# Ending and beginning products by token tile, and eight weight places in the MLPs of a two-block transformer kernel

## The diff under test

The output products of the last groups of an MLP (of the last weight halves of a mixer) are ordered so that tile 0 is complete before tile 1's are made. The norm steps of both tiles, and the features of each tile, are put in one order (`BETWEEN`) on all engines; features are made per tile (128 columns instead of 256). `entry` begins the next stage row by row of features: tile 0 first, then tile 1, with the tokens as stationary operand and 256 weight columns as moving operand. In the MLPs this makes the first two groups (squared ReLU) or the first group (SwiGLU) with tokens in the rows; their results are transposed on TensorE (`turn_begun`). In the stick-breaking stage the first projection is now v0 instead of k0. Four further places for weight halves (SPARE) are used in the MLPs, and output products of the squared-ReLU MLP follow three groups later instead of one. PSUM banks are exchanged accordingly. The number of filler products is 18 per entry into an MLP and 2 per entry into an attention stage, where there were 15 and 4.

```diff
-S_ORDER = "k0 v0 q0 k1 v1 q1 k2 v2 q2 k3 v3 q3".split()
+S_ORDER = "v0 k0 q0 k1 v1 q1 k2 v2 q2 k3 v3 q3".split()
...
-BETWEEN = [int(c) for c in "0000101011011011"]
-BETWEEN_LAST = [int(c) for c in "0000101011111"]
-WARM = 15, 4, 14
-TAIL = 2
+BETWEEN = steps_of(
+    "sq.0.0 mx.0.0 sq.0.1 r0.0 mx.0.1 sq.1.0 ad.0.0 hs.0.0 ad.0.1 hs.0.1 mx.1.0 r1.0 xn.0.0 sq.1.1 r0.1 xn.0.1 fe.0.0 "
+    "mx.1.1 fe.0.1 ad.1.0 fe.0.2 ad.1.1 fe.0.3 hs.1.0 fe.0.4 hs.1.1 fe.0.5 r1.1 fe.0.6 xn.1.0 fe.0.7 xn.1.1 "
+    "fe.1.0 fe.1.1 fe.1.2 fe.1.3 fe.1.4 fe.1.5 fe.1.6 fe.1.7")
+BETWEEN_LAST = steps_of("sq.0.0 mx.0.0 sq.0.1 r0.0 mx.0.1 sq.1.0 ad.0.0 ad.0.1 mx.1.0 sq.1.1 r0.1 mx.1.1 ad.1.0 ad.1.1")
+WARM = {0: 14, 1: 18, 2: 2, 3: 18, 4: 2, 5: 18}
 
...
+        MLP = {2: ("relu2", 16, 2, 3), 4: ("swiglu", 11, 1, 1), 6: ("swiglu", 11, 1, 1)}
+
         def mlp_tiles(r, ups, down, n):
-            for g in range(n + 1):
+            lag = MLP[r][3]
+            for g in range(n + lag):
                 if g < n:
                     for i, (w, c0) in enumerate(ups):
                         w_cols(("up", r, g, i), w, c0 + 256 * g, 256)
-                if g >= 1:
-                    w_rows(("out", r, g - 1), down, 2 * (g - 1), 2, 0, 1024)
+                if g >= lag:
+                    w_rows(("out", r, g - lag), down, 2 * (g - lag), 2, 0, 1024)
...
+        SLOTS = [(WH[:, i, :], WL[:, i, :]) for i in range(4)]
+        PAIR = {0: (WH[:, 0:2, :], WL[:, 0:2, :])}
+        for j in range(2):
+            spare = [SPARE[:, 2 * (1 - j) + i, :].rearrange("p (s c) -> p s c", s=2) for i in range(2)]
+            SLOTS += [(spare[0][:, i, :], spare[1][:, i, :]) for i in range(2)]
+            PAIR[4 + 2 * j] = spare[0], spare[1]
...
+        slot, held_by, before = [], {}, []
+        for n in range(NHALF):
+            r = next((r for r, (a, b) in MLP_AT.items() if a <= n < b), None)
+            if r is None:
+                end = min(a for a, _ in MLP_AT.values() if a > n)
+                slot.append((n - end) % 4)
+            else:
+                a, b = MLP_AT[r]
+                head = (0, 1, 4, 5, 2, 3, 6, 7, 4, 5)[:8 + (b - a) % 8]
+                slot.append(head[n - a] if n - a < len(head) else (n - b) % 8)
+            before.append(held_by.get(slot[n]))
+            held_by[slot[n]] = n
...
-        TURN = [0 if r == 1 else 4 for r in range(6)]
-        LAST_OUT |= {2: half_of(("out", 2, 15), 1), 4: half_of(("out", 4, 10), 1), 6: half_of(("out", 6, 10), 1)}
+        SUMS = [0, 4, 0, 0, 4, 4, 0]
+        TURN = [4, 0, 4, 4, 0, 0]
...
+            def entry(r, first):
+
+                x = target[r]
+
+                def turn(c, k):
+                    b, o = TURN[r] + k % 4, 256 * (k // 4) + 128 * c
+                    pe.wait_ge(*xn_done(r, c, k // 4))
+                    pe.wait_ge(*emptied[b])
+                    e.transpose(PS[:, b, o:o + 128], XN[:, c, 128 * k:128 * k + 128], idn).then_inc(*turned.step((r, c, k)))
+                    emptied[b] = ulo[r, x, c, k]
+
+                keep_warm(WARM[r], TURN[r] + 3)
+                for k in range(4):
+                    turn(0, k)
+                for c in range(2):
+                    for k in range(8):
+                        if k < 4:
+                            turn(c, k + 4)
+                        pe.wait_ge(*ulo[r, x, c, k])
+                        first(c, k)
+                        if c == 0 and k == 5:
+                            for j in range(4):
+                                turn(1, j)
+                if r == 4:
+                    for b in range(4):
+                        emptied[TURN[4] + b] = ulo[4, "u", 4 + b]
+
+            def first_rows(n, banks, uh, ul, off):
+
+                def first(c, k):
+                    wh, wl = both(n + k // 4)
+                    if k == 0:
+                        pe.wait_ge(*emptied[banks[c]])
+                    if k % 4 == 0:
+                        pe.wait_ge(*LO[n + k // 4])
+                    t = slice(off + 128 * c, off + 128 * c + 128)
+                    ins = mm3(PS[:, banks[c], 0:256], uh[:, k, t], ul[:, k, t], wh[:, k % 4, :], wl[:, k % 4, :], k == 0, k == 7)
+                    if c == 1 and k % 4 == 3:
+                        ins.then_inc(s_half, 1)
+                return first
+
+            def first_up(r):
+
+                n = half_of(("up", r, 0, 0))
+                pairs = pair_of(n), pair_of(n + 2)
+
+                def first(c, k):
+                    t = slice(16 + 128 * c, 144 + 128 * c)
+                    for i, (wh, wl) in enumerate(pairs):
+                        b = SUMS[r - 1] + 2 * c + i
+                        if k == 0:
+                            pe.wait_ge(*LO[n + 2 * i])
+                            pe.wait_ge(*LO[n + 2 * i + 1])
+                            pe.wait_ge(*emptied[b])
+                        ins = mm3(PS[:, b, 0:256], UH[:, k, t], UL[:, k, t], wh[:, :, k, :], wl[:, :, k, :], k == 0, k == 7)
+                        if k == 7:
+                            emptied[b] = f_2[r, "t", c]
+                            if c == 1:
+                                ins.then_inc(s_half, 2)
+                            elif i == 1:
+                                ins.then_inc(*first_p.step((r, 0)))
+                return first
...
             def out_last(r, ns, ks, ready):
 
...
+                h = len(ns) // 2
+                parts = [range(0, h), range(h, len(ns))]
+                turns = [(0, 0, parts[0]), (0, 1, parts[0]), (0, 0, parts[1]), (0, 1, parts[1]), (1, 0, range(len(ns))), (1, 1, range(len(ns)))]
+                for c, m, part in turns:
+                    for i in part:
+                        pe.wait_ge(*LO[ns[i]])
+                        pe.wait_ge(*ready[i])
+                        last = i == len(ns) - 1
+                        ins = out_part(r, ns[i], ks[i], c, m, False, last)
+                        if (c, m) == (1, 1):
+                            ins.then_inc(s_half, 1)
+                        elif last:
                             ins.then_inc(*summed.step((r, c, m)))
                 for b in range(4):
                     emptied[SUMS[r] + b] = mixed[b // 2][r, b % 2]
 
...
+            def mlp(r):
+                kind, count, begun, lag = MLP[r]
                 nb = 1 if kind == "relu2" else 2
...
+                ub = SUMS[r - 1]
+                ready = [ulo[r - 1, "u", 1, k] for k in range(8)]
+
+                def turn_begun():
+                    for g in range(begun):
+                        b = ub + 2 + g
+                        pe.wait_ge(*f_2[r, "t", 1])
+                        for c in range(2):
+                            for j in range(2):
+                                o = 256 * g + 128 * j
+                                ins = e.transpose(PS[:, b, 256 * j + 128 * c:256 * j + 128 * c + 128], FB[:, c, 1, o:o + 128], idn)
+                        ins.then_inc(*f_t.step((r, g)))
+                        emptied[b] = f_lo[r, g]
+
+                tail = []
+                for g in range(begun, count + lag):
                     if g < count:
                         for i in range(nb):
...
+                            b = ub + ((g - begun) * nb + i) % 4
                             for m in range(2):
                                 up(half_of(("up", r, g, i), m), b, 256 * m, 16, UH, UL, ready)
                             emptied[b] = f_1[r, g] if nb == 2 and i == 0 else f_2[r, g]
...
+                            if g == begun and i == 0:
+                                turn_begun()
+                    if g >= lag:
+                        p = g - lag
+                        for j in range(2):
+                            n, k = half_of(("out", r, p), j), 2 * (p % 4) + j
+                            if p < count - 2:
+                                out_half(r, n, k, f_lo[r, p], p == 0 and j == 0)
+                            else:
+                                tail.append((n, k, f_lo[r, p]))
+                out_last(r, *zip(*tail))
+
...
-
-            u2 = [ulo[2, "u", k] for k in range(8)]
+            entry(1, first_up(2))
+            mlp(2)
+            entry(2, first_rows(half_of(("aqkv", 0)), (0, 1), UH, UL, 16))
+            emptied[0], emptied[1] = dp_a[0, 0], dp_a[0, 1]
+
...
-            features(3)
-            mlp(4, 3)
-            features(4)
+            entry(3, first_up(4))
+            mlp(4)
+            entry(4, first_rows(half_of(("bqkv", 0)), (6, 7), MH, ML, 0))
...
-                    act(half_view(WH, n_), half_src(n_), ACT.Copy).then_inc(s_hi, 1)
+                    if before[n_] is not None:
+                        ac.wait_ge(s_half, before[n_] + 1)
+                    if spare_free.get(n_):
+                        ac.wait_ge(*spare_free[n_])
+                    act(hi_of(n_), half_src(n_), ACT.Copy).then_inc(s_hi, 1)
...
+                def sq(c, i):
+                    ac.wait_ge(*sum_done(r, c, i))
```

(105 more changed lines are left out.)

269 lines of the change are left out of this document (116 added, 153 removed).

## The program it belongs to

```python
u = rms_norm(h, norm_mix_pre[l])
proj = u @ w_in[l]
...
h = h + rms_norm(mix, norm_mix_post[l])
u = rms_norm(h, norm_mlp_pre[l])
f = jnp.square(jax.nn.relu(u @ w_up[l])) @ w_down[l]
h = h + rms_norm(f, norm_mlp_post[l])
...
def swiglu(h, w_gate_up, w_down):
    gate, up = jnp.split(h @ w_gate_up, 2, axis=-1)
    return (jax.nn.silu(gate) * up) @ w_down
...
    x = x + rms_norm_2(m, mix_post_g[layer])
    f = swiglu(rms_norm_2(x, ffn_pre_g[layer]), ffn_w_gate_up[layer], ffn_w_down[layer])
    x = x + rms_norm_2(f, ffn_post_g[layer])
```

## Where the time went without the edit

| what | us |
|---|---|
| median of 3 runs | 1132.24 (1125.76 to 1132.62) |
| the profiled execution | 1129.53 |
| span of its trace | 1127.7 |
| TensorE products busy, share | 1068.8, 95% |
| VectorE busy, share | 635.2, 56% |
| ScalarE busy, share | 566.0, 50% |
| GpSimd busy, share | 173.8, 15% |
| mean granted TensorE clock | 0.977 of full |

### One profiled run, no edit

The page is one execution under the profiler, slowest core; times in us unless marked ns, Lnnn a source line. Parts: engine busy times, 40 slices in busy tenths (PEclk is TensorE's granted clock), DMA queues, the critical chain, the costliest instruction groups (busy, mean ns, idle before and its releaser), DMA issues.

```text
span 1127.7 us, 17817 instructions
## 1 busy us (share of the span) xinstructions
PE 1068.8 (95%) x7471; PEld 972.7 (86%) x7471; DVE 635.2 (56%) x906; ACT 566.0 (50%) x965; POOL 173.8 (15%) x134
## 2 busy tenths in 40 slices
PE   6997989999999999988889999999999999999997
PEld 5987978888899998987669999998999878999997
DVE  4696932476555556058865555556533446554554
ACT  6753253355445456554345444445676666444443
POOL 1040001010000001966441000000332220000000
PEclk9998997999999999999899999999999999999999
DMA  8332200064565654533234556555343334556551
GB/s 257 113 112 75 74 3 1 1 205 143 176 207 172 215 171 150 185 115 112 76 121 148 189 171 209 189 170 186 116 146 113 113 112 134 190 181 196 192 174 73
DMA packets 114975, 160.42 MB, mean 142 GB/s; under 512 B 3776, under 2 KB 99136, under 8 KB 114896
## 3 DMA queue, kind: packets, MB, share of 16 engines
q1 hardware_dynamic: 114896, 159.29, 43.6%
HBM read 158.23 MB, written 1.05 MB: 141 GB/s over the span
## 4 chain that ended last, share of the span: by engine, by line
PE 85%; DVE 7%; ACT 4%; issue 2%; POOL 1%; DMA 0%; SPq 0%; DVEq 0%; POOLq 0%; ACTq 0%
PE PS L588 23%; PE PS L590 23%; PE PS L589 23%; ACT SCR L1236 3%; PE PS L829 1%; PE PS L615 1%; DVE SCR L2107 1%; PE PS L834 1%; PE PS L1197 1%; DVE H L1685 1%; PE PS L1220 1%; PE PS L1121 1%; PE PS L1208 1%; POOL SM L2182 1%; PE PS L981 1%
## 5 line engine op out<-in xcount | busy, mean ns | idle before, releaser
L1638 DVE TENSOR_TENSOR WL<-RAW,WH 128x1024 fp32r<-128x1024 f32 (+1 forms) x243 | 301.0, 1247 | 217.6 <-ACT WH L1236 217.4
L1236 ACT ACTIVATE WH<-RAW 128x1024 fp32r<-128x1024 f32 (+1 forms) x291 | 304.1, 1054 | 220.4 <-PE PS L590 220.1
L588 PE MATMUL PS<-UH,WH 128*128 128x256 f32 (+2 forms) x1160 | 327.8, 283 | 2.7 <-DVE WL L1638 1.3
L590 PE MATMUL PS<-UH,WL 128*128 128x256 f32 (+2 forms) x1160 | 327.4, 282 | 0.0
L589 PE MATMUL PS<-UL,WH 128*128 128x256 f32 (+2 forms) x1160 | 327.3, 282 | 0.0
L588 PEld LDWEIGHTS PS<-UH,WH 128*128 128x128 f32 (+1 forms) x1160 | 218.4, 188 | 5.4 <-issue 2.2
L589 PEld LDWEIGHTS PS<-UL,WH 128*128 128x128 f32 (+1 forms) x1160 | 217.7, 188 | 1.7
L590 PEld LDWEIGHTS PS<-UH,WL 128*128 128x128 f32 (+1 forms) x1160 | 218.6, 188 | 0.5
L588 PE MATMUL PS<-WH,MH 128*128 128x512 f32 (+1 forms) x464 | 177.8, 383 | 5.2 <-DVE ML L2113 3.0
L589 PE MATMUL PS<-WL,MH 128*128 128x512 f32 (+1 forms) x464 | 175.4, 378 | 0.0
L590 PE MATMUL PS<-WH,ML 128*128 128x512 f32 (+1 forms) x464 | 175.2, 378 | 0.0
(11 more groups left out here) (276 smaller groups left out, 1233.5 us busy)
## 6 DMA issues: line engine op xcount, KB each, us to landing
RAW<-in_gu SPq DMA_DIRECT2D x44, 1024.0 KB, 5.1
RAW<-in_dn SPq DMA_DIRECT2D x22, 1024.0 KB, 4.9
RAW<-in_w_up SPq DMA_DIRECT2D x16, 1024.0 KB, 5.7
RAW<-in_w_down SPq DMA_DIRECT2D x16, 1024.0 KB, 4.9
RAW<-in_a_qkv SPq DMA_DIRECT2D x12, 1024.0 KB, 5.2
RAW<-in_w_in SPq DMA_DIRECT2D x11, 1024.0 KB, 5.3
RAW<-in_kv_w SPq DMA_DIRECT2D x8, 1024.0 KB, 5.5
RAW<-in_w_out SPq DMA_DIRECT2D x4, 1024.0 KB, 4.8
```

Of the source, the lines that this page charges most:

```text
L588: e.matmul(o, lh, rh, start=start, stop=False)
L590: return e.matmul(o, ll, rh, start=False, stop=stop)
L1236: return e.activation(o, i, func, bias=bias, scale=scale, accum_out=acc)
L1638: e.tensor_tensor(half_view(WL, n_), half_src(n_), half_view(WH, n_).bitcast(F32), SUB).then_inc(s_lo_dve, 1)
```

## Measured

The kernel needs nearly the same time, 0.36% less.

The changed kernel took 1124.06 us (median of 19 runs, 1120.76 to 1129.45) against 1130.8 for the kernel before (19 runs, 1123.91 to 1133.03); the ratio is 0.9964, 95% interval 0.9946 to 0.9981: about 4 us, or 0.36%, faster. The runs of either kernel fall into two bands some 5 us apart, which differ by the granted clock, so the medians lie further apart (6.7 us) than the ratio says: 10 of 19 runs after lie in the lower band, 3 of 19 before.

What follows compares the result with a forecast made beforehand. The prediction took TensorE to bound the kernel wherever it multiplies, with the steps between stages open. Three MLP entries saving 7 us and two attention entries saving 7 us took 14 us off 1132, giving 1118 us, range 1109 to 1128.

Steps and rivals of the forecast that it cites:

- five shorter steps between stages: Entries into three MLPs and two attention stages, 46 us in all: 7 us saved in the MLPs, 7 us in attention.
- a gain of over 1%: Outcome for the whole kernel: faster by over 1%, chance 0.62; within 1% had 0.30.
- Chain from tile 0's sums to its first split features near 6.3 us: At a stage entry: square, root, additions, second square, root and scaling, transpose and split of tile 0 take near 6.3 us.
- The first group of an MLP ends 3.1 us earlier: At three MLP entries: its 96 products end near 20 us instead of 23.1, counted from the end of tile 0's sums.
- The transposes of its result: Extra transposes behind an MLP's first group give back 0.6 to 1.1 us, leaving 2.0 to 2.5 saved per MLP.
- the forecast's 9.2: Step in the old kernel from last output product to next stage's first product: 9.2 us, 927.9 to 937.1.
- The first attention projections save 3.4 us, twice: At two attention entries: the first projection's 48 products end near 16.8 us instead of 20.2; 7 us in all.
- The attention stages keep their length: Beyond the entry savings, the start, the attention stages and the 8 us tail were to keep their length.
- More places for weight halves buy nearly nothing: In 256-column products of one line only 2.7 us of waits stand ahead, 1.3 for a split half; places alone save little.
- Late splits hold up the second group: At entries: weight splits ScalarE and VectorE put off until features are done delay it; with the clock drop, 4 us per entry.
- the forecast's way to a slower kernel: Rival at the entries: late splits and a dropped clock lose 4 us each, giving 1138 us; slower by over 1%, chance 0.08.
- The dropped clock: At each entry: features at half the products' pace and cut filler lower the granted clock; with late splits, 4 us lost.

## Review

### Why the gain was a third of the forecast

The forecast was 14 us off, from five shorter steps between stages. The kernel got about 4 us faster (1130.8 to 1124.06 by medians, ratio 0.9964, 0.9946 to 0.9981); in the two profiled executions the stages behind the first mixer, whose products alone the change reorders, got 5.5 us shorter. The direction held, but a gain of over 1%, which had the best chance, did not come. The attention stages gave 9.5 us where 7 were forecast; the MLPs took back 4.0 where 7 were to be gained. That the time still fell in the range of 1109 to 1128 is in part luck: the attention stages gave 2.5 us more than the forecast had, for reasons that it did not name.

**The main cause: the three MLPs, which the sum had 7 us shorter, became 4.0 us longer. Their first groups of products ended 5.4 us earlier in all, where the sum had 9.3, and 9.4 us came on behind them: 4.4 for products that read the new weight places, 3.1 of waits for weight halves split late, 1.8 for transposes (0.1 is not assigned). The sum priced the transposes alone, at 2 to 3 us, and put the places and the waits at nothing.** Three edits that act on these two alone (a weight half split ahead of the activation, output weights back in the old places, a shift of the new ones by 32 bytes) took 4.0 us out of the MLPs, which then stood at +0.2, −0.3 and +0.1 us against before, and the kernel at 1120.09 us.

1. *Chain from tile 0's sums to its first split features near 6.3 us.* It took 7.7 to 8.2 us into the MLPs. The links were right, as 6.5 us are left without what holds them up; what failed is that the sum had the links alone and left out what else stands in the queues of the same engines. At the last entry tile 0's last sums are ready at 923.5. ScalarE copies weight halves of the next MLP first and squares these sums at 924.47, 1.0 us late. VectorE splits such halves until 925.4 and comes to the root step, which stood 0.7 us behind the start of that square before, 1.5 us behind it, at 925.96. This is 1.7 us into the first and the third MLP, 1.2 into the second, and 1.9 into stick-breaking. Into differential attention, where no weight half stands in front, tile 0's second square on ScalarE waits 1.2 us instead behind the first square of tile 1, which the one order of all engines puts ahead of it. No run took these hold-ups out; they are read from the traces. ScalarE, then VectorE, in the changed kernel:

```profile
924.47 0.60 ACT L1367 ACTIVATE SCR<-PS 128x512 f32<-128x512 f32 x1
```

```profile
923.09 2.35 DVE L1798 TENSOR_TENSOR SPARE<-RAW,SPARE 128x1024 fp32r<-128x1024 f32 x2
925.36 0.68 DVE L1828 SCALAR_TENSOR_TENSOR SCR<-PS,WROW 128x512 f32<-128x512 f32 x1
```

2. *The first group of an MLP ends 3.1 us earlier.* It ended 1.5, 2.2 and 1.7 us earlier, 5.4 in all instead of 9.3, which fits features that come 1.4 to 1.9 us later than the sum had them (point 1). Rows of features come at 0.8 us each, so the first group is bound by features for a while. The transposes of its result, priced at 0.6 to 1.1 us each, took 0.9, 0.4 and 0.4. That first products begun row by row are what gains is shown: with both tiles transposed before the first product, the kernel took 1155.77 us, 27 us more behind the first mixer, some of it at a reduced clock. (The step from the last output product to the first product took 9.4 us before, from 927.73; the forecast's 9.2 counts from the first filler.)

3. *The first attention projections save 3.4 us, twice.* The first projection of differential attention ended 2.6 us earlier. In stick-breaking, where the change swaps the first two, they both ended 2.1 us earlier. The mechanism was right; the size was 0.8 and 1.3 us too large, with the hold-ups of point 1. With the old order at the ends of the stages, where tile 0 is complete 2.7 us later, this gain fell by 1.6 and 0.9 us only; why not by the whole is not shown.

4. *The attention stages keep their length.* This missed in the kernel's favour. Behind its first projections differential attention got 3.8 us shorter. Most of it comes from a part of the change that the diff above does not show: the first three weight halves of the next MLP are split by VectorE and not by GpSimd. In the kernel before, GpSimd splits one of them beside VectorE's four scalings of the heads:

```profile
576.14 2.37 POOL L2178 TENSOR_TENSOR WL<-RAW,WH 128x1024 fp32r<-128x1024 f32 x1
```

```profile
576.20 3.24 DVE L2107 SCALAR_TENSOR_TENSOR SCR<-SCR,SM,ROWS 128x128 f32<-128x128 f32 x4 [2.99 <-POOL SM L2182]
```

After, the same four take 1.13 us:

```profile
580.32 1.13 DVE L2290 SCALAR_TENSOR_TENSOR SCR<-SCR,SM,ROWS 128x128 f32<-128x128 f32 x4
```

With these splits given back to GpSimd the scalings took 3.23 us again and the stage got 3.2 us longer: 1.6 because they ended later, and 1.6 from a stretch of 3.4 us at half clock (1.2 GHz), which slows the output products behind them. Both kernels with GpSimd's split there show this stretch, and none of the eight with VectorE's, so it goes with the split. The other 0.6 us of the 3.8 is not assigned. Stick-breaking got 1.0 us shorter behind its first projections, since the last output products are now ordered and awaited part by part: with the old order and its one wait for all put back, it was 1.0 us longer again. On the split, the Trainium skill ("SBUF — State Buffer", "SBUF: two separate sides") says that VectorE, in an operation with two inputs in SBUF, and GpSimd hold a shared pair of ports one at a time, for a whole instruction; the trace agrees, as the first of the four scalings lasted 2.45 us beside GpSimd's 2.37 and each of the others 0.34.

5. *More places for weight halves buy nearly nothing.* They cost 4.4 us. Products of 512 columns start every 234 ns when the moving operand is read from the new places, and every 227 ns from the old: 1.3, 1.1 and 1.1 us, 3.6 in all for 525 products. Products of 256 columns with a weight half in a new place as stationary operand started every 118.7 ns instead of 118.1 or less, 0.8 us in all. The second part is alignment: with the new places shifted by 32 bytes it was gone. The first is not: that shift left 233 ns, and 32768 bytes lower in the partition (234) and another distance between high and low part (233) did not change it. With the output weights back in the old places the MLPs got 0.6, 0.5 and 0.5 us shorter and those products started every 227 ns by the median. That the places make it is shown; what about them is open.

6. *Late splits hold up the second group*, the forecast's way to a slower kernel, which its sum put at nothing, came true in the two SwiGLU MLPs, at 1.1 us each: the activation of the first group needs a table on ScalarE, loaded in 1.28 us, and the copy of a weight half waits behind it. With this half taken first, each of these MLPs got 0.8 us shorter. Squared ReLU has no such load and no such wait. Ahead of the last groups of these two MLPs TensorE waits another 0.5 us each for a weight half. The Trainium skill ("ScalarE: Activation LUTs", "What ACT_TABLE_LOAD costs") gives 1283 ns for such a load, and the trace agrees at 1.28 us; the drain of about 1380 ns that it adds does not show: the next activation starts 1.30 us after the load began. The dropped clock that stood beside this in the forecast did not come in the MLPs: the clock there is 1.00 in both traces until 1120 us. The filler was not cut there (36 short products, where 30 and 8 stood at each of the five entries before), but into the attention stages, to 4. There a stretch of 3.4 us at half clock does begin near 3 us behind the last output product of the second MLP in five of the seven other kernels begun row by row; stick-breaking took 142.8 to 142.9 us in these five and 142.9 in the changed kernel, which has none.

The account behind the first mixer, from the two traces, in us:

| term | change |
|---|---|
| first groups of the MLPs | −1.5, −2.2, −1.7 |
| new places as moving operand | +3.6 |
| new places as stationary operand | +0.8 |
| wait ahead of the second group, SwiGLU | +2.2 |
| wait ahead of the last groups, SwiGLU | +0.9 |
| transposes of the begun groups | +1.8 |
| not assigned in the MLPs | +0.1 |
| first attention projections | −2.6, −2.1 |
| end of differential attention | −3.8 |
| end of stick-breaking | −1.0 |
| sum | −5.5 |

The ratio's interval is 2 to 6 us. The gain lies wholly in the attention stages, 4.8 of it in their ends, which the forecast left as they were.

### What to carry to other kernels

Where a step between stages is shortened, look for what else stands in the queues of the engines of the chain: work that was put there to be hidden in the old wait, such as weight splits or a table load, becomes the new wait. Price an added buffer also by the products that will read it, by the distance of their starts: here 7 ns in each of 167 to 191 products took back 1.1 to 1.3 us of the 1.5 to 2.2 that an entry had gained. Compare by stage, and set the clock's part aside, before a total is explained.

### What was not expected of the hardware

- A 512-column fp32r product took 233 to 234 ns from start to start with its moving operand in one region of SBUF and 227 ns in another; neither 32 bytes, 32768 bytes nor another spacing of the parts changed this by more than 1 ns. For 256-column products with their stationary operand there, the shift by 32 bytes did count: 118.7 ns on average before it, 118.1 behind it.
- Four scalings of VectorE took 3.24 us beside a GpSimd subtraction of 2.37 us, and 1.13 us without it; the first alone bore the difference (2.45 us, the others 0.34 each).
- At the last entry, a wait of TensorE of 13 us with 4.2 us of filler was followed by a stretch at half clock (products of 0.41 us instead of 0.28, for 2.7 us); the changed kernel's wait of 6 us with 4.2 us of filler was not. A wait of 3.5 us with 0.6 us of filler, into stick-breaking, ran into such a stretch in some of the kernels and not in others.
